# Normed rows turned by DMA transposes from SBUF to SBUF instead of TensorE and a PSUM bank

### What is the reference?

```python
def rms_norm(x, g):
    xf = x.astype(jnp.float32)
    y = xf * lax.rsqrt(jnp.mean(xf * xf, axis=-1, keepdims=True) + EPS)
    return (y * g.astype(jnp.float32)).astype(x.dtype)

def even_layer(x, ...):          # odd_layer begins and ends in the same way
    h = rms_norm(x, pre_g)
    z = jnp.einsum("btd,de->bte", h, w_in)          # 1024 -> 6 x 512
    ...
    o = jnp.einsum("bte,ed->btd", jnp.concatenate([ya, yb], axis=-1), w_out)
    return x + rms_norm(o, post_g), new_a, new_b
```

### What does the change do?

TensorE no longer turns the normed rows, and the bank `HT`, its signal and the bf16 identity go. ScalarE issues for each tile one DMA transpose that reads the 128 rows of `HB` and writes them with features on partitions to `H`. Both issues of a step stand together in ScalarE's program, behind the squares of the output tiles: in odd steps that is ahead of the instruction that takes the convolution out of PSUM, where the copies stood behind it. What waited for TensorE's turns before `HB` is written again now waits for the transfers.

```diff
-        def h_turn(st, ti):                      # TensorE's program
-
-            if st is None or ti >= st.nt:
-                return
-            pe.wait_ge(*S.h.at((st.si, ti)))
-            if ti > 0:
-                pe.wait_ge(*S.hev.at((st.si, ti - 1)))
-            elif st.prev is not None:
-                pe.wait_ge(*S.hev.at((st.prev.si, st.prev.nt - 1)))
-            for k in range(8):
-                ins = pe.transpose(out=HT[:, k, :], in_=HB[:, ti, k * 128:(k + 1) * 128], identity=IDB[:, :])
-            ins.then_inc(*S.ht.up((st.si, ti)))
...
             outproj(st.prev, 0)
             outproj(st.prev, 1)
-            h_turn(st.nx, 0)
             inproj(st, 4)
-            h_turn(st.nx, 1)
             inproj(st, 5)
...
                 if ti == 0 and st.prev is not None:
-                    a.wait_ge(*S.ht.at((st.prev.si, st.prev.nt - 1)))
+                    a.wait_ge(*S.hev.at((st.prev.si, st.prev.nt - 1)))
                     a.wait_ge(*S.rsp.at(st.prev.si))
...
-        def h_evac(st, ti):                      # ScalarE's program
-            if st is None or ti >= st.nt:
-                return
-            a.wait_ge(*S.ht.at((st.si, ti)))
-            if ti == 0 and st.si >= 2:
-                two = steps[st.si - 2]
-                a.wait_ge(*S.pp.at((two.si, "gb" if two.par == 0 else "gd")))
-            copy(H[:, st.si % 2, :, ti * 128:(ti + 1) * 128], HT[:, :, :]).then_inc(*S.hev.up((st.si, ti)))
+        def h_turn(st):
+
+            if st is None:
+                return
+            for ti in range(st.nt):
+                a.wait_ge(*S.h.at((st.si, ti)))
+                if ti == 0 and st.si >= 2:
+                    two = steps[st.si - 2]
+                    a.wait_ge(*S.pp.at((two.si, "gb" if two.par == 0 else "gd")))
+                a.dma_start_transpose(out=H[:, st.si % 2, :, ti * 128:(ti + 1) * 128], in_=HB[:, ti, :]).then_inc(
+                    *S.hev.up((st.si, ti), 16))
...
             post_square(st.prev, 0)              # even step
             post_square(st.prev, 1)
-            h_evac(st.nx, 0)
-            h_evac(st.nx, 1)
+            h_turn(st.nx)
             a.wait_ge(*S.pp.at((st.si, "gb")))
...
             post_square(st.prev, 0)              # odd step
             post_square(st.prev, 1)
+            h_turn(st.nx)
             if st.kind == "s":
                 gd_silu(st)
             a.wait_ge(*S.pp.at((st.si, "conv")))
...
             ins.then_inc(*S.yn0.up(st.si))
-            h_evac(st.nx, 0)
-            h_evac(st.nx, 1)
```

More of the change, by code:

```diff
@@ L47 @@
 SIGNALS = (
-    "pp", "ht", "lnm", "lnv", "lnb", "rsum",
+    "pp", "lnm", "lnv", "lnb", "rsum",
     "px", "zc", "tap", "msp", "mso", "lst", "ga", "gb", "hev", "th", "sgc", "nt", "vn_a", "yn0", "ysq", "sgd", "yn1", "cdo",
@@ L176, in emit @@
     IDENT = sb("IDENT", [128, 128])
-    IDB = sb("IDB", [128, 128], BF16)
     ONESF = sb("ONESF", [128, 128])
@@ L200, in emit @@
     U = es.enter_context(nc.psum_tensor("U", [128, 3, 1024], F32))
-    HT = es.enter_context(nc.psum_tensor("HT", [128, 8, 128], BF16))
     ML = es.enter_context(nc.psum_tensor("ML", [128, 512], F32))
@@ L477, in pe_program @@
         pe.wait_ge(*S.setup.at("all"))
-        for ti in range(2):
-            h_turn(steps[0], ti)
+        pe.wait_ge(*S.c_id.at("all"))
         for st in steps:
@@ L672, in act_program @@
         pre_square(steps[0])
-        for ti in range(2):
-            h_evac(steps[0], ti)
+        h_turn(steps[0])
         for st in steps:
@@ L954, in sgu_bias @@
             ins.then_inc(*S.bias.up("all" if i else (0, 3)))
-        v.wait_ge(*S.c_id.at("all"))
-        v.tensor_copy(out=IDB[:, :], in_=IDENT[:, :])
         v.memset(XEB[:, :], 0.0)
```

### What does the profiler show before the change?

How to read it: one execution, slowest core, us unless ns; L and a number is a source line. 1 busy time by engine, 2 the same in 40 slices (tenths; PEclk the granted TensorE clock), 3 DMA queues, 4 the chain that set the end, 5 groups by cost and what they waited for, 6 DMA issues and landing times.

```text
span 1220.6 us, 28053 instructions; the slowest of 8 cores (1199.9 to 1220.6 us)
## 1 busy us (share of the span) xinstructions
PE 1111.8 (91%) x10996; PEld 857.8 (70%) x11032; DVE 707.1 (58%) x1041; ACT 475.7 (39%) x761; POOL 175.0 (14%) x334
## 2 busy tenths in 40 slices
PE   3599989999899987999889999999989998799994
PEld 2477777777667765777667777777767776577772
DVE  3377876765445453555466677677635555455544
ACT  2233343343334442445443434333334434245432
POOL 2022110112111110111211213011211111011110
PEclk9799999999899997999999999999989999899997
DMA  9968841228992555234799233212693444724221
GB/s 162 177 148 145 181 141 35 70 89 129 212 222 71 123 141 147 77 109 122 126 178 169 75 96 119 91 64 86 100 208 85 107 133 110 179 75 109 75 70 41
DMA packets 71298, 146.41 MB, mean 120 GB/s; under 512 B 7264, under 2 KB 40928, under 8 KB 71136
## 3 DMA queue, kind: packets, MB, share of 16 engines
q1 hardware_dynamic: 37600, 110.80, 31.5%
q0 software_dynamic: 33568, 33.82, 21.1%
HBM read 115.57 MB, written 40.50 MB: 128 GB/s over the span
## 4 chain that ended last, share of the span: by engine, by line
PE 72%; DMA 11%; DVE 5%; ACT 4%; issue 4%; POOL 2%; SPq 1%; ACTq 0%; DVEq 0%; POOLq 0%
PE U L311 46%; PE U L341 13%; PE U L396 5%; DMA BIG<-XEB 5%; DMA RING<-w_in 3%; PE U L321 3%; PE HT L355 2%; SPq L1146 1%; DMA y_p<-XT 1%; DVE U L704 1%; ACT HB L504 1%; DMA XT<-y_p 1%; ACT BIG L550 1%; DMA XT<-xp 1%; DVE XT L707 1%
## 5 line engine op out<-in xcount | busy, mean ns | idle before, releaser
L311 PE MATMUL U<-H,RING 128*128 128x256 bf16 (+1 forms) x6336 | 689.9, 270 | 17.1 <-DMA RING<-w_in 8.0
L311 PEld LDWEIGHTS U<-H,RING 128*128 128x128 bf16 x6336 | 594.5, 99 | 90.2 <-issue 20.5
L341 PE MATMUL U<-RING,YB 128*128 128x512 bf16 x1070 | 241.7, 384 | 10.8 <-DVE YB L732 10.0
L341 PEld LDWEIGHTS U<-RING,YB 128*128 128x128 bf16 x1088 | 107.3, 99 | 139.6 <-issue 18.8
L704 DVE SCALAR_TENSOR_TENSOR U<-U,SM,GPOST 128x1024 f32<-128x1024 f32 x68 | 87.8, 1291 | 59.7 <-POOL SM L1009 59.2
L492 ACT ACTIVATE H<-HT 128x1024 bf16<-128x1024 bf16 x68 | 69.7, 1026 | 90.4 <-PE HT L355 90.4
L694 DVE SCALAR_TENSOR_TENSOR HB<-XT,SM,GPRE 128x1024 bf16<-128x1024 f32 x68 | 84.5, 1282 | 28.3 <-POOL SM L998 28.3
L521 ACT ACTIVATE T<-U 128x1024 bf16<-128x1024 f32 x68 | 69.5, 1021 | 70.5 <-PE U L341 67.6
L995 POOL TENSOR_SCALAR SM<-SM 128x2 f32<-128x2 f32 (+1 forms) x36 | 8.8, 243 | 609.5 <-ACT HB L504 609.5
L396 PE MATMUL U<-BIG,WP 128*32 128x256 bf16 (+1 forms) x2304 | 70.9, 287 | 23.4 <-DMA BIG<-XEB 21.0
L707 DVE TENSOR_TENSOR XT<-XT,U 128x1024 f32<-128x1024 f32 x68 | 83.1, 1222 | 7.1
(11 more groups left out here) (88 smaller groups left out, 864.4 us busy)
## 6 DMA issues: line engine op xcount, KB each, us to landing
y_p<-XT SPq DMA_DIRECT2D x64, 512.0 KB, 3.6
RING<-w_in POOLq DMA_DIRECT2D x24, 1024.0 KB, 26.5
XT<-y_p SPq DMA_DIRECT2D x48, 512.0 KB, 5.0
BIG<-XEB SPq DMA_DIRECT2D x64, 287.0 KB, 5.2
XT<-xp SPq DMA_DIRECT2D x16, 512.0 KB, 5.4
RING<-w_out POOLq DMA_DIRECT2D x8, 1024.0 KB, 40.0
BIG<-XEB SPq DMA_DIRECT2D x8, 608.0 KB, 10.8
GPRE<-norm_pre SPq DMA_DIRECT2D x4, 512.0 KB, 7.4
```

The source lines that it names most:

```text
L311: ins = pe.matmul(u4(st, name)[:, g, :], lhsT=RING[:, slot(st, c), k, g * 128:(g + 1) * 128], rhs=H[:, st.si % 2, k, 0:st.n], start=(k == ...
L341: ins = pe.matmul(un(st, name)[:, hf * 512:(hf + 1) * 512], lhsT=YB[:, k, ti * 128:(ti + 1) * 128], rhs=RING[:, slot(st, 6 + hf), k, :], s ...
```

### How long did it take before?

| | |
|---|---|
| time, median of 3 runs (lowest to highest) | 1211.48 us (1210.93 to 1212.12) |
| the profiled execution: its own time | 1221.6 us |
| its span on the slowest core, core 6 | 1220.6 us |
| TensorE busy | 1111.8 us, 91% |
| VectorE busy | 707.1 us, 58% |
| ScalarE busy | 475.7 us, 39% |
| GpSimd busy | 175.0 us, 14% |
| chain that ended last | TensorE 72%, DMA 11%, VectorE 5%, ScalarE 4% |
| moved by DMA | 146.41 MB, mean 120 GB/s |
| mean granted TensorE clock, core 6 | 0.965 |

### What was predicted before the run?

The prediction took TensorE to bound the kernel (busy 91% of the span). Its terms, -42 + 18 x 4.2 = +34 us, less about 6 us absorbed by other waits, gave some 28 us of loss: 1240 us, range 1172 to 1390.

### What happened to the run time?

The edit cost 4.2% of the run time.

The changed kernel took 1264.47 us (median; 1211.8 us before, measured beside it): the ratio is 1.042, with a 95% interval of 1.040 to 1.044, a loss of 52.7 us.

What follows compares the result with a forecast made beforehand.

Steps and rivals of the forecast that it cites:

- TensorE bounds the kernel, and without its turning matmuls 40 us could be had.: TensorE, busy for 91% of the span, loses eight turning matmuls per tile; about 40 us gained if every transfer landed in time.
- In every even step two transposes take 8.5 us against 5.5 us of slack, so 18 steps lose 3 us each.: Between the squares' end and the next step's first matmul, both transposes land too late, at 3 us per even step.
- Stores and loads of x share the engines with the transposes.: On the DMA engines, given as one ground for estimating 8.5 us for both transposes, with small pieces and one-behind-the-other issue.
- Odd steps lose nothing.: In odd steps the convolution and two projections follow the squares, leaving some 11 us free for the transposes.
- The prediction's own condition for this: The long upward tail: transposes of over 12 us each would stall odd steps too.
- A stall costs 1.2 us of clock.: On TensorE, which comes back from idling at a lower clock: 1.2 us added per stall.
- The sum.: Whole kernel: -42 + 18 x 4.2 = +34 us, less about 6 us that other waits absorb, some 28 us slower.
- Two transposes within 6 us leave no stall: 1175 us.: Strongest way to the other side: transposes land like plain transfers of this size, about 1175 us; chance of faster 0.33.

### Why the range held and the mechanism behind it did not

The main cause of the loss is that the transposes, small packets on the DMA engines that also bring the weights, land late wherever weights are loading. TensorE waited 106.5 us for turned rows, in eight of 36 blocks, where it had waited 38.3 us before. With the weight loads after the first 12 chunks cut, the changed kernel fell by 73 us, to 1191.43 us (one execution), while the kernel before with the same cut fell by only about 20 us, to 1195.42 us: without the loads the loss is gone.

- *TensorE bounds the kernel, and without its turning matmuls 40 us could be had.* The first half was right. The term was mis-sized: it summed busy times of 0.61 us per turned tile, but these overlap with the matmul that follows, and from a turn's start to the next projection's start it was 0.44 us (642.17 to 642.61 us). Undisturbed steps of prompt blocks became shorter by 0.9 us, two tiles' worth, in odd layers (33.99 to 33.10 us from output projection to output projection) and mostly in even ones. The two timelines of even steps, first before, then after:

```profile
835.70 6.85 PE L341 MATMUL U<-RING,YB 128*128 128x512 bf16 x31
...
864.90 6.85 PE L341 MATMUL U<-RING,YB 128*128 128x512 bf16 x31
```
```profile
832.69 7.07 PE L339 MATMUL U<-RING,YB 128*128 128x512 bf16 x32
...
861.15 7.07 PE L339 MATMUL U<-RING,YB 128*128 128x512 bf16 x32
...
889.45 2.75 PE L339 MATMUL U<-RING,YB 128*128 128x512 bf16 x12
```

  29.20 us became 28.46 us in the first and 28.30 us in the second. Over 68 tiles of 0.44 us that is about 30 us, not 42. Part of it goes to a wait that the turns had covered: the projection that now comes sooner must wait for the output rows to leave PSUM (12.7 us in seven waits; 6.0 us on the same core before).
- *In every even step two transposes take 8.5 us against 5.5 us of slack, so 18 steps lose 3 us each.* This step failed. One transpose landed after 4.7 us at the median, and the second was issued 1.3 us behind the first, so that both take some 6 us; undisturbed even steps went on without a wait. The estimate spread a cost over all even steps that belonged to a few places.
- *Stores and loads of x share the engines with the transposes.* The sharing was right, the partner wrong: the prediction did not ask which transfers run at the moment of each issue. Weight loads use over 80% of the engines' time around a layer's boundary, and there landings reached 28.4 us, because the engines start one packet of weights for each small packet of a transpose. The waits are 21.4, 9.0 and 22.0 us at the three layer boundaries, where the kernel before had none. At the program's start they are 33.2 and 12.5 us, but there the kernel before waited too, and its first output projection came only 7.5 us earlier (80.56 us on core 3, then 88.02 us). Two waits behind the large shifted copies of the samples (608 KB each) add 7.9 us.
- *Odd steps lose nothing.* Wrong at the same places: the last step of the second layer is odd and lost 9.0 us, with 7.7 us more because the second issue held ScalarE for 10.18 us. The prediction's own condition for this, transposes of over 12 us, was met there, at 28.4 us.
- *A stall costs 1.2 us of clock.* Too small for long stalls: it was 2.7 us after a 21 us wait (96 matmuls in 13.37 instead of 10.64 us), at a granted clock of 0.50, which is the 1.2 GHz level.
- *The sum.* On core 3 of both kernels, TensorE waits 68.2 us more for turned rows, 8.8 us less for weights and shifted copies (probably because the longer stalls cover them), 6.7 us more for output rows to leave PSUM and 7.7 us more for the convolution that ScalarE took out of PSUM late, and it is busy for 23.2 us less, the lower clock behind the stalls included: 50.6 us, where the core's span grew by 50.4 us (1209.9 to 1260.3 us). The predicted 28 us had the right sign, and the time fell into the range, by a mechanism that the trace does not show: 76 us of stalls had been laid on 18 steps. In that the forecast was lucky.
- *Two transposes within 6 us leave no stall: 1175 us.* That holds wherever no weights move, and the forecast for it was not far off: with plain copies in 2-KB pieces, whose landings stayed under 13 us, cores 0 to 3 took 1170 to 1183 us.

That it is packets that wait, and not the turning, was shown by copies of the same bytes on the same queue: in 256-byte pieces they waited 103.8 us and landed after up to 28.3 us, like the transposes; in 2-KB pieces 31.0 us, most of it at the start, and 12.7 us. With TensorE turning the seven blocks that had waited longest or stood behind the samples, the kernel took 1223.35 us, because the next blocks met the same loads; with eleven blocks it took 1201.66 us, 0.988 (0.984 to 0.993) of the kernel before. That the queues take turns packet by packet is seen in equal counts (257 packets of transposes and 260 of weights in 2 us); these turns took 24.5 of the 28.8 us from issue to use at the first layer boundary. The 4.1 us before the first packet were not explained, and the number of packets was not parted from their size.

### What carries over to other kernels?

Before moving work from an engine to DMA, list what the DMA engines carry at each place where the new transfer must land, not the mean load: here a transfer of many small packets landed in 4.7 us at the median and in 28 us beside bulk loads, and the one at a layer's boundary cost 9 to 22 us of waiting, against some 7.5 us that a layer's nine steps can gain (17 tiles of 0.44 us). Keep the old path where bulk loads run, or use large pieces where the layout allows it. Size a gain on TensorE from start to start of the work behind it, not from busy times.

### What did the runs show of the hardware?

- Issuing a transpose held ScalarE for 1.23 to 1.29 us when the engines were free, and for up to 11.29 us beside weight loads. A plain copy of 256 KB in 256-byte pieces held it for 0.60 us, for up to 0.97 us beside the weight loads of the layer boundaries and up to 5.1 us behind the samples' copies. An issue is not free for the engine's own program.
- Queues that had work on the same engines started packets in equal numbers, whatever their size: in 2 us beside weight loads the queue of x started 127 packets (0.48 MB), that of the weights 126 (0.13 MB) and that of the transposes 126 (0.03 MB).
- Beside weight loads the first packet of a transpose started 4.1 us after its issue, against 1.1 us in undisturbed steps.
- Turning costs the transfer little: 4.7 us to landing at the median against 3.6 us for the plain copy in pieces of 256 bytes. The Trainium skill's page "Advanced Engine Details and Errata", section "X-Bar Transpose (TRN2)", says that transposes are as fast as ordinary transfers. Here the median was 1.1 us longer at about the same packet size, and 2.0 us longer than that of the copy in 2-KB pieces, at 2.7 us.
